# A hybrid attention layer on eight cores: another order of its work from score 14 on

## The edit

From score 13 on the words stand in another order; what is computed is the same. The number of low parts on GpSimd stays at 12. One `Wh` of the first stage moves over a line end only. `XU0` and `XU1` are words that no engine acts on. The branch products keep their four units, but the unit `BRnsa.1` now starts before `BRdil.0`, and the last four output parts are ordered `WO.0` before `WO.1`.

```diff
--- before.py
+++ after.py
@@ -124,8 +124,8 @@
 
 ORDER = """
 F F F NM0 F F F F GB Wl SQ0 F Wh F GC XT0 F F NM1 SQ1 F Wl F VN7:0 F Wh XT1 VN7:1 SQ2 NM2 NM3 SQ3 E VN3:0 XT2 E VN3:1 SQ4 NM4
-    XT3 Wh E Wl VN4:0 NM5 SQ5 Wl Wh GW VN4:1 XT4 SQ6 E VN5:0 VN5:1 SQ7 NM6 NM7 XT5 Wl Wh Q0:0 Wl Wh VN6:0 E VN6:1 XT6 XT7 Wl Wh
-    Wl Wh Q0:1 E Kslc.0:0 E Kslc.0:1 QE0 Kslc.1:0 E Wh QT0 Kslc.1:1 Wl VT:0 VT:1
+    XT3 Wh E Wl VN4:0 NM5 SQ5 Wl Wh GW VN4:1 XT4 SQ6 E VN5:0 VN5:1 SQ7 NM6 NM7 XT5 Wl Wh Q0:0 Wl Wh VN6:0 E VN6:1 XT6 XT7 Wl
+    Wh Wl Wh Q0:1 E Kslc.0:0 E Kslc.0:1 QE0 Kslc.1:0 E Wh QT0 Kslc.1:1 Wl VT:0 VT:1
 S0 E VTT N0 Ck.0:0 X0 Ck.1:0 VTE
 S1 T0 L0 Wh N1 X1 Ck.1:1 E Wh Ck.0:1 E
 S2 PV0 Wh T1 Kwin.0:0 L1 N2 X2 Wl E Kwin.0:1
@@ -139,19 +139,19 @@
 S10 E COv:1 Wh K0.0:1 T9 Wl X10 Wh Wh L9 PV8 K0.1:0 Wh N10 Wl
 S11 Q1:0 X11 Wl T10 N11 Wh PV9 L10 Q1:1 Wl E K0.1:1 O9
 S12 E T11 L11 V0.0:0 PV10 N12 Wl V0.0:1
-S13 Wl X12 PV11 E Wh T12 N13 V0.1:0 X13 L12 V0.1:1 O11
-S14 T13 L13 PV12 X14 N14 Z0:0 E Wh PV13 T14
-S15 Wl Wl Wh L14 N15 Wp V0.2:0 Z0:1 X15 Wh T15 PV14 L15 V0.2:1 QT1 E V0.3:0 Wh V0.3:1 E QE1 O13
-S16 E Z1:0 Wp Wh Wh Wp ZT0 Wl PV15 Wp Wh X16 N16 O15 Z1:1
-S17 T16 K2.0:0 E X17 L16 Wh K2.0:1 Wh PV16 N17 G0 ZT1 G1
-S18 E T17 K2.1:0 X18 L17 K2.1:1 N18 Wp Wl
-S19 L18 PV17 E T18 V1.0:0 Wh V1.0:1 X19 Wl Wh PV18 N19 Wl E
-S20 T19 Wh Wh V1.1:0 MG1:0 Wp X20 N20 Wl E V1.1:1 MG1:1 Wh L19 E Wh V1.2:0 V1.2:1 E Wp
-S21 O17 T20 O19 E PV19 X21 K3.0:0 G2 L20 K3.0:1 Wl K3.1:0 E Wh K3.1:1 Wl N21 E Wh V1.3:0 V1.3:1
-S22 Wh T21 Wl PV20 X22 Wh BRnsa.0:0 L21 N22 Wl E O21 BRnsa.0:1 Wp Wh PV21 Wh T22 X23
-S23 Wl Wh Wp MG2:0 N23 Wh MG3:0 PV22 Wh Wh L22 Wh T23 MG2:1 MG3:1 Wl Wl PV23 Wl Wh Wh Wl E L23 E Wp BRdil.0:0 Wl Wp BRdil.1:0
-    O23 BRdil.0:1 Wh BRdil.1:1 G3 BRnsa.1:0 Wl Wh TB Wl Wh E Wh Wl E MT0 MT1 ME0 E BRnsa.1:1 Wp WO.1:0 Wh MT2 Wh ME1 Wl WO.0:0
-    MT3 Wl WO.1:1 ME2 Wh WO.0:1 Wl WO.0:2 ME3 WO.0:3 Wh Wl WO.1:2 Wh Wl WO.1:3 Wh Wl E E
+S13 Wl X12 PV11 E Wh T12 N13 V0.1:0 X13 L12 V0.1:1 O11 XU0 XU1 T13
+S14 PV12 L13 X14 N14 Wh Z0:0 E Wl PV13
+S15 Wh T14 L14 Wl N15 V0.2:0 PV14 L15 X15 Z0:1 Wh T15 V0.2:1 QT1 V0.3:0 V0.3:1 E O13 Wh QE1 E Wp
+S16 Wh Wp Wp Wh X16 Wh ZT0 Wl N16 O15 E Z1:0 E PV15 Wp Z1:1
+S17 T16 G0 X17 G1 Wp Wh Wh L16 K2.0:0 K2.0:1 ZT1 N17 PV16
+S18 E T17 K2.1:0 X18 Wl N18 L17 K2.1:1
+S19 Wh E X19 T18 Wl V1.0:0 PV17 V1.0:1 Wh N19 L18 E PV18
+S20 X20 T19 Wh Wh V1.1:0 Wl L19 MG1:0 Wl E V1.1:1 Wh MG1:1 V1.2:0 K3.0:0 V1.2:1 E N20 E Wh Wp O17 T20
+S21 O19 E X21 PV19 Wp G2 L20 Wl K3.0:1 K3.1:0 K3.1:1 E Wh Wl N21 E Wh V1.3:0 Wh V1.3:1
+S22 T21 PV20 Wl X22 Wl L21 BRnsa.0:0 Wh N22 E O21 BRnsa.0:1 Wp Wh Wh PV21
+S23 T22 X23 Wh Wl N23 Wh Wh MG3:0 Wh Wp L22 MG2:0 Wh PV22 T23 MG2:1 MG3:1 Wl PV23 BRdil.1:0 Wl Wh Wl Wl E TB Wp Wh L23
+    BRnsa.1:0 Wl BRdil.0:0 O23 Wh BRdil.0:1 BRdil.1:1 G3 Wp Wl Wh E Wl Wh E E MT0 Wh ME0 MT1 ME1 Wh BRnsa.1:1 Wl WO.0:0 MT2
+    WO.1:0 MT3 Wp E Wl WO.1:1 Wh WO.0:1 Wh ME2 Wl WO.0:2 ME3 Wl Wh Wl WO.0:3 Wh WO.1:2 WO.1:3 Wl Wh Wl E E
 """
 WORDS = ORDER.split()
```

## What the kernel has to compute

```python
xn   = rmsnorm(h, norm_g)
proj = xn @ w_in                      # q, k, v of both branches, gates z, merge gates mg
o_nsa = g0 * attend(compressed) + g1 * attend(selected) + g2 * attend(window 512)
o_nsa = o_nsa * silu(z_n)
o_dil = dilated_attention(q_d, k_d, v_d) * silu(z_d)   # patterns (128,1), (512,4), (2048,16)
merged = sigmoid(mg[0]) * (o_nsa @ w_br_nsa) + sigmoid(mg[1]) * (o_dil @ w_br_dil)
out = rmsnorm(h + merged @ w_out, final_g)
```

## Where the time went without the edit

| | |
|---|---|
| time, median of 3 runs | 318.52 us (318.51 to 318.54) |
| the profiled execution | 319.22 us, span 317.5 us on its slowest core (core 1) |
| spans of the eight cores | 314.6 to 317.5 us |
| PE (TensorE) | 304.0 us busy, 96% |
| DVE (VectorE) | 222.5 us, 70% |
| ACT (ScalarE) | 204.5 us, 64% |
| POOL (GpSimd) | 42.9 us, 14% |
| low part of one chunk (128x1024), VectorE | 1249 ns mean, x39 |
| low part of one chunk (128x1024), GpSimd | 2556 ns mean, x9 |
| weight chunk | 512 KB |

### One profiled run, no edit

The page is one execution under the profiler, slowest core; times in us unless marked ns, Lnnn a source line. Parts: engine busy times, 40 slices in busy tenths (PEclk is TensorE's granted clock), DMA queues, the critical chain, the costliest instruction groups (busy, mean ns, idle before and its releaser), DMA issues.

```text
span 317.5 us, 4861 instructions; the slowest of 8 cores (314.6 to 317.5 us)
## 1 busy us (share of the span) xinstructions
PE 304.0 (96%) x1823; PEld 267.6 (84%) x1823; DVE 222.5 (70%) x408; ACT 204.5 (64%) x342; POOL 42.9 (14%) x40
## 2 busy tenths in 40 slices
PE   8689999999999999999999999999999999998992
PEld 6589988889988888887899999889999888786771
DVE  2769971648978877988688837656813556887994
ACT  3669865645554554947683674888644377897752
POOL 2020510000000001000000063330033100446400
PEclk9899999999999999999999999999999999999997
DMA  7838684200212240412413251522306306999901
GB/s 177 286 91 312 219 233 166 66 3 0 86 49 68 66 159 22 132 68 79 148 51 123 73 194 67 200 67 68 117 17 199 132 2 180 279 291 310 309 23 68
DMA packets 16361, 41.26 MB, mean 130 GB/s; under 512 B 1665, under 2 KB 7969, under 8 KB 16210
## 3 DMA queue, kind: packets, MB, share of 16 engines
q1 hardware_dynamic: 14832, 37.03, 36.9%
q0 software_dynamic: 1008, 2.83, 2.9%
q10 hardware_dynamic: 498, 1.09, 1.1%
HBM read 40.42 MB, written 0.52 MB: 129 GB/s over the span
## 4 chain that ended last, share of the span: by engine, by line
PE 82%; DVE 7%; ACT 5%; DMA 2%; issue 2%; SPq 0%; ACTq 0%; DVEq 0%
PE ps L574 20%; PE ps L576 20%; PE ps L575 20%; PE ps L783 6%; PE ps L752 6%; PE ps L740 3%; PE ps L739 3%; DMA raw<-in_w_chunks 2%; PE ps L594 2%; DVE wl L1036 1%; ACT ka L879 1%; DVE kb L1056 1%; PE ps L697 1%; DVE pt L1249 1%; ACT prob L994 0%
## 5 line engine op out<-in xcount | busy, mean ns | idle before, releaser
L574 PE MATMUL ps<-wh,xh 128*128 128x256 f32 (+1 forms) x224 | 71.1, 317 | 3.0 <-DVE xl L1189 2.1
L575 PE MATMUL ps<-wl,xh 128*128 128x256 f32 (+1 forms) x224 | 69.5, 310 | 0.0
L576 PE MATMUL ps<-wh,xl 128*128 128x256 f32 (+1 forms) x224 | 69.5, 310 | 0.0
L848 ACT ACTIVATE wh<-raw 128x1024 fp32r<-128x1024 f32 x48 | 49.8, 1055 | 17.2 <-PE ps L576 13.0
L574 PE MATMUL ps<-xh,wh 128*128 128x512 f32 (+2 forms) x136 | 52.5, 386 | 0.1
L576 PE MATMUL ps<-xh,wl 128*128 128x512 f32 (+2 forms) x136 | 51.4, 378 | 0.0
L575 PE MATMUL ps<-xl,wh 128*128 128x512 f32 (+2 forms) x136 | 51.3, 377 | 0.0
L1036 DVE TENSOR_TENSOR wl<-raw,wh 128x1024 fp32r<-128x1024 f32 x39 | 48.5, 1249 | 3.2 <-ACT wh L848 3.1
L574 PEld LDWEIGHTS ps<-wh,xh 128*128 128x128 f32 x224 | 42.8, 191 | 5.9 <-DVE xl L1189 2.3
L576 PEld LDWEIGHTS ps<-wh,xl 128*128 128x128 f32 x224 | 42.7, 191 | 2.3
L575 PEld LDWEIGHTS ps<-wl,xh 128*128 128x128 f32 x224 | 42.8, 191 | 1.8
(11 more groups left out here) (214 smaller groups left out, 481.4 us busy)
## 6 DMA issues: line engine op xcount, KB each, us to landing
raw<-in_w_chunks SPq DMA_DIRECT2D x50, 512.0 KB, 4.1
xt<-in_x SPq DMA_DIRECT2D x8, 512.0 KB, 6.2
over_h<-in_w_chunks SPq DMA_DIRECT2D x6, 512.0 KB, 6.7
over_l<-in_w_chunks SPq DMA_DIRECT2D x6, 512.0 KB, 7.3
w<-in_w POOLq DMA_DIRECT2D x1, 1024.0 KB, 10.5
table<-in_tab_slc POOLq DMA_DIRECT2D x1, 512.0 KB, 3.8
table<-in_tab_dil ACTq DMA_DIRECT2D x1, 512.0 KB, 4.0
x_own<-in_x POOLq DMA_DIRECT2D x1, 512.0 KB, 4.2
```

The costliest lines, as they stand in the source:

```text
L574: nc.tensor.matmul(dst, lh, rh, start=first, stop=False, skip_group_check=True)
L575: nc.tensor.matmul(dst, lh, rl, start=False, stop=False, skip_group_check=True)
L576: return nc.tensor.matmul(dst, ll, rh, start=False, stop=last, skip_group_check=True)
L848: nc.scalar.activation(high, given, ACT.Copy).then_inc(s_wh, 1)
```

## Forecast, written ahead of the run

The prediction took TensorE to bound the kernel where the change acts, with only idle time to win: 318.52 - 1.0 - 0.3 + 0.5 = 317.7 us, range 316.2 to 319.6 us.

## On the chip

The kernel now needs 1.5% more time.

The changed kernel takes 323.83 us (median of 5 runs, 323.06 to 323.91) against 318.51 us before. The ratio is 1.0154, with a 95% interval of 1.0138 to 1.0170, so it is slower by 5.3 us. Ratios here are of the fast executions alone, without those in which one die ran at a lower clock and some per cent longer, so they can differ by up to 0.1% from the quotient of two medians.

What follows compares the result with a forecast made beforehand.

Steps and rivals of the forecast that it cites:

- the allowance for the tail: Behind the last weighing by values: new short waits of TensorE, as VectorE and ScalarE work in the same chains, cost 0.5 us.
- TensorE is the limit and its work stays the same: From score 14 on: matmuls run almost without a break and their sum stays, so only idle time can be won.
- 1.0 us won at the wait for the gated dilated output: After the last weighing: another half unit, 1.4 us, stands before the half needing that output, covering a 1.1 us wait.
- 0.3 us won at the wait for a softmax row: TensorE's wait of 0.6 us for a normalized softmax row: 0.3 us of it counted as won.
- GpSimd beside VectorE's PSUM work: It may shorten some VectorE operations, but VectorE isn't what limits, so nothing was counted for it by itself.
- The tail after the last matmul is left alone: Final norm and store: the change leaves TensorE's idle time after 312 us alone, so no term was counted.
- The rival: Branch half unit drawn forward: TensorE waits 1.7 us for its weight chunk, nothing won, 320.2 us; no separate chance given.

## Afterwards

### Why the prediction was wrong

The kernel became slower by 5.3 us (323.83 us), where 317.7 us was predicted, with a range up to 319.6 us. The step that failed is the allowance for the tail: 0.5 us for new short waits of TensorE, and nothing for the final norm. The main cause of the loss is that behind the last weighing by values VectorE's cut of the first output chunk (the subtraction that gives the low part of the first 512 KB of output weights) stood late in VectorE's order and beside a cut on GpSimd: it took 2.57 us instead of 1.22 us, TensorE stood still for 2.25 us in front of the output projection, and on six of eight cores its clock then fell to half for 3.4 us. With this one cut drawn forward alone, the time from the last weighing to the last matmul fell from 26.7 to 23.7 us, 3.0 of the 5.3 us. The second cause is a table load of 1.28 us on ScalarE between the last matmul and the Sqrt of the final norm, where nothing hides it.

- **TensorE is the limit and its work stays the same.** Right. Its matmuls were as many, and up to the last weighing the two orders took the same 125.2 us from the scores of item 13 on. With the new order up to item 22 alone the kernel took 318.21 us against 318.37 us.
- **1.0 us won at the wait for the gated dilated output, since a third half unit (six matmuls of a branch product) stands in front of it.** Mis-sized: the wait fell from 1.09 to 0.70 us. The half unit did cover it, but beside GpSimd's cut VectorE's two additions that fold the last item's output took 1.81 us instead of 0.84 us. With the first output chunk cut earlier and the early Sqrt set behind the last Tanh, GpSimd's cut came earlier, the additions took 0.83 us, and the wait was gone, all 1.09 us of it. So the mechanism is right. The time gained by it was mostly taken back by the short waits of the next points.
- **0.3 us won at the wait for a softmax row.** It won nothing: that wait of 0.6 us went, and one of 0.5 us for a low part of transposed rows came.
- **0.5 us for new short waits of the tail.** This is the step that failed. It was a round number put in place of a reading of VectorE's and ScalarE's order behind the last weighing. What stood there was 2.25 us of one wait (0.3 us before), 0.35 us of another, 1.55 us of half clock on six cores, and 1.28 us of table load. Even with the earlier cut and the later Sqrt, which undo the large losses, the waits around the transposes of the merged rows and in front of the output projection cost 1.0 us more than before.
- **GpSimd beside VectorE's PSUM work was given nothing by itself.** It should have had a price, as a loss. Two of the last GpSimd cuts did not meet PSUM work but VectorE operations with two SBUF operands. With the second output chunk cut on VectorE instead, the cut of the first took 1.21 us, no core fell to half clock, and the kernel took 321.27 us against 318.37 us.
- **The tail after the last matmul is left alone.** Wrong. The diff moved the early dummy Sqrt (word `TB`), which fetches the table for the final norm ahead of time, in front of a Tanh (the eviction of `MG3`). The words `TB` and `E` show it once one counts which unit each `E` evicts. The Tanh brings its own table, and the Sqrt's has to be loaded again at the end. With this alone in the kernel before, it took 320.10 us against 318.37 us, and from the last matmul to the Sqrt it was 3.24 us instead of 1.97 us.
- **The rival: the half unit drawn forward waits for its weight chunk, as the DMA engines are busy.** Not seen: no wait of TensorE in front of that half unit stands in the trace, though the DMA engines stayed at 0.96 to 0.99.

The terms add up in the traces. From the last weighing to the last matmul the earlier cut takes the time from 26.7 to 23.7 us, and additions that are hardly held any more, with the wait behind them, take it from 23.7 to 22.75 us. From the last matmul to the Sqrt it falls from 3.25 to 1.97 us. Together that is 5.2 us. With all three undone, and the rest of the change kept, the kernel took 318.49 us against 319.19 us of before on the same chip (ratio 0.9983, 0.9961 to 1.0004), so whether the rest of the new order is worth a little stays open.

### What to carry to other kernels

When an order of instructions changes, read the tail engine by engine and word by word: which table ScalarE holds at each step up to the last function, and which VectorE operations with two SBUF operands run beside each GpSimd operation. In a kernel like this one, put a GpSimd operation beside VectorE only where VectorE reads PSUM or can be late, and start VectorE's urgent one first. A wait of about two microseconds in front of a dense stretch of matmuls cost 1.7 times its length here on the cores whose clock fell behind it (2.25 us and 1.55 us more).

### What the runs showed of the hardware

- VectorE and GpSimd shut each other out for whole instructions when both read two SBUF operands. With GpSimd first, an addition of 0.42 us took 2.46 us and ended 0.3 us behind GpSimd, and a cut of 1.22 us took 2.57 us and ended 1.1 us behind it. With VectorE first, GpSimd's cut took 3.27 us instead of 2.4 us. Two VectorE operations with one operand in PSUM took 0.76 us together beside GpSimd's cut, as much as without it.
- The same waits did not give the same clock. In the changed kernel core 0, whose TensorE was busy 1.75 us of the 4 us from 298 to 302, fell to half clock for 3.4 us; core 2, with 1.76 us in the same window, did not. With the second output chunk cut on VectorE, TensorE was busy 2.23 us of those 4 us (core 5), and no core fell.
- Of three table loads of 1.28 us on ScalarE in the tail, the one between the last matmul and the Sqrt cost its full length. With the early Sqrt moved in the kernel before, the other two were hidden on six of eight cores. In the changed order the first of them also held up the high part that GpSimd waits for, and so put GpSimd's cut onto VectorE's additions (1.81 us instead of 0.84 us).
